# Four one-chunk instructions in place of one for each forget-gate and query weight sum on GpSimd

### What is the reference?

```python
def reference(x, ...):
    for l in range(DEPTH):                                  # DEPTH = 2
        h = rms_norm(x, norm_mix[l])                        # (1, 256, 1024)
        proj = h @ w_in[l]
        hq, hf, hi, hgate, aq, ak, av = jnp.split(proj, IN_SPLITS, axis=-1)   # 512 columns each
        y_hg = hgrn2_mixer(hq, hf, hi, hgate, lbs[l], hg_out_norm[l])
        y_att = dilated_attention_mixer(aq, ak, av, positions)
        x = x + jnp.concatenate([y_hg, y_att], axis=-1) @ w_out[l]
        x = x + memory_cross_attention(rms_norm(x, norm_cross[l]), ...)
        x = x + hierarchical_moe(rms_norm(x, norm_ffn[l]), ...)
    return rms_norm(x, norm_final)
```

### What does the change do?

Each of the eight weight sums (four in each layer) is written as four instructions, one for each chunk of 512 columns. The semaphore that tells of a finished sum is raised by the last of the four, and GpSimd waits for it after each sum, as before.

```diff
 
                 def h_weights(i, dst, one, two):
 
-                    minus(dst, one, two, ALU.subtract).then_inc(h_weight_sum, 1)
+                    for c in range(4):
+                        last = minus(dst[:, c, :], one[:, c, :], two[:, c, :], ALU.subtract)
+                    last.then_inc(h_weight_sum, 1)
                     pool.wait_ge(h_weight_sum, 4 * L + i)
```

### What does the profiler show before the change?

How to read it: one execution, slowest core, us unless ns; L and a number is a source line. 1 busy time by engine, 2 the same in 40 slices (tenths; PEclk the granted TensorE clock), 3 DMA queues, 4 the chain that set the end, 5 groups by cost and what they waited for, 6 DMA issues and landing times.

```text
span 986.9 us, 12300 instructions
## 1 busy us (share of the span) xinstructions
PE 959.2 (97%) x4968; PEld 530.1 (54%) x4968; DVE 516.1 (52%) x903; ACT 143.3 (15%) x343; POOL 135.4 (14%) x131
## 2 busy tenths in 40 slices
PE   8999999999999999999999999999999999999995
PEld 7668445669575454343334954465974433333332
DVE  2524486766553334332445676676656544444443
ACT  3202000411010111111112100041120111111012
POOL 3066132000010000000001943210000100000001
PEclk9999999999999999999999999999999999999999
DMA  9963301963379999999999360076396899999995
GB/s 353 425 255 129 129 1 32 398 256 115 142 278 383 419 423 419 421 422 420 421 421 421 141 256 1 1 305 257 132 360 268 333 422 420 420 420 421 421 415 225
DMA packets 45119, 293.65 MB, mean 298 GB/s; under 512 B 5504, under 2 KB 5760, under 8 KB 13312
## 3 DMA queue, kind: packets, MB, share of 16 engines
q1 hardware_dynamic: 38432, 266.88, 66.5%
q10 hardware_dynamic: 5472, 21.72, 5.6%
q0 software_dynamic: 1152, 4.19, 1.1%
HBM read 283.33 MB, written 9.44 MB: 297 GB/s over the span
## 4 chain that ended last, share of the span: by engine, by line
PE 90%; DVE 4%; DMA 3%; SPq 1%; POOL 1%; issue 1%; ACT 1%; POOLq 0%; DVEq 0%; ACTq 0%
PE bank L1088 21%; PE bank L1164 11%; PE bank L631 9%; PE bank L649 6%; PE bank L861 6%; PE bank L651 6%; PE bank L723 5%; PE bank L915 5%; PE bank L979 5%; PE bank L751 5%; DVE x L2090 3%; DMA ring<-in_w_experts 3%; PE bank L621 2%; PE bank L787 2%; PE bank L1122 1%; PE bank L933 1%
## 5 line engine op out<-in xcount | busy, mean ns | idle before, releaser
L1088 PE MATMUL bank<-ring,hT 128*64 128x512 f32 x704 | 181.4, 593 | 0.0
L1088 PEld LDWEIGHTS bank<-ring,hT 128*64 128x64 f32 x704 | 58.1, 137 | 91.1 <-issue 91.1
L631 PE MATMUL bank<-ring,hT 128*128 128x512 f32 x192 | 85.6, 599 | 0.0
L2125 DVE SCALAR_TENSOR_TENSOR y_low<-bank,wsm,y_high 128x512 fp32r<-128x512 f32 x32 | 24.0, 750 | 102.7 <-ACT y_high L1425 102.6
L1478 POOL TENSOR_TENSOR sm<-sm 128x1 f32<-128x1 f32 x4 | 0.8, 188 | 446.1 <-ACT both L1282 240.8
L631 PEld LDWEIGHTS bank<-ring,hT 128*128 128x128 f32 x192 | 35.5, 190 | 40.7 <-issue 40.2
L1164 PE MATMUL bank<-ring,xs 128*64 128x512 f32 x224 | 56.7, 595 | 0.0
L861 PE MATMUL bank<-ring,hT 128*128 128x512 f32 x128 | 56.3, 595 | 0.1
L1164 PE MATMUL bank<-ring,og 128*64 128x512 f32 x128 | 43.5, 596 | 1.4 <-DMA ring<-in_w_experts 1.3
L1088 PE MATMUL bank<-work,hT 128*64 128x512 f32 x96 | 42.4, 593 | 0.3 <-DMA work<-in_w_experts 0.3
L2090 DVE TENSOR_TENSOR x<-bank,x 128x512 f32<-128x512 f32 x64 | 40.2, 683 | 2.1 <-DVE x L2090 0.5
(11 more groups left out here) (321 smaller groups left out, 1675.7 us busy)
## 6 DMA issues: line engine op xcount, KB each, us to landing
ring<-in_w_experts SPq DMA_DIRECT2D x140, 1024.0 KB, 17.9
ring<-in_w_mix SPq DMA_DIRECT2D x60, 1024.0 KB, 16.9
work<-in_w_experts SPq DMA_DIRECT2D x20, 1024.0 KB, 16.0
late<-in_w_mix ACTq DMA_DIRECT2D x4, 2048.0 KB, 9.8
late<-in_w_experts SPq DMA_DIRECT2D x8, 1024.0 KB, 15.0
keys<-in_w_experts SPq DMA_DIRECT2D x8, 1024.0 KB, 19.8
both<-in_w_experts SPq DMA_DIRECT2D x8, 1024.0 KB, 24.1
ring<-in_w_experts SPq DMA_DIRECT2D x10, 512.0 KB, 16.4
```

The source lines that it names most:

```text
L631: last = nc.tensor.matmul(b[:, :], lhs[:, c, m * P:(m + 1) * P], w[:, c, :], start=(c == 0), stop=(c == C - 1))
L1088: last = nc.tensor.matmul(banks[2 + g][b2 * CAP:(b2 + 1) * CAP, :], rows_T_of(p)[:, c, b2 * CAP:(b2 + 1) * CAP], w, start=(c == 0), stop=( ...
```

### How fast was the old version?

| what | before |
|---|---|
| time, median of three runs | 988.55 us (988.45 to 990.0) |
| profiled execution: its time, its span | 988.73 us, 986.9 us |
| TensorE busy | 959.2 us (97%) |
| VectorE busy | 516.1 us (52%) |
| ScalarE busy | 143.3 us (15%) |
| GpSimd busy | 135.4 us (14%), 131 instructions |
| chain of waits that ended last: TensorE's share | 90% |
| the eight sums that the diff touches (L1508) | 36.8 us |

### What was expected?

TensorE was taken to bound the kernel; layer 2's second weight sum, ending at 553.4 to 554.2 us but wanted at 552.2, stalls it 1.2 to 2.0 us, less 0.2 already lost: 1.4 net, giving 989.9 us, range 988.4 to 991.1.

### Did it help?

The edit hardly moved the run time (+0.18%).

| | before | after |
|---|---|---|
| time, median of 22 runs each | 989.07 us (987.88 to 990.55) | 990.85 us (989.64 to 992.52) |
| ratio, with 95% interval | | 1.0018 (1.0012 to 1.0023) |
| profiled execution: time, span | 988.73 us, 986.9 us | 990.84 us, 989.0 us |
| GpSimd's three sums at the start, layer 1 | 13.70 us | 14.97 us |
| the same three, layer 2 | 14.39 us | 16.67 us |

A forecast was written before the change was run, and what follows sets the result against it.

The forecast's parts named there:

- Layer 1 hides it: Layer 1: the added GpSimd time is hidden, three sums ending near 66.8 us, before TensorE begins h_1 at 67.7 us.
- The fixed cost of a sum: GpSimd's weight sums: as four instructions with three more gaps, a sum takes about 5.3 us, against 4.57 us undisturbed.
- The token sums slip in between: Layer 2: VectorE's four token sums finish before GpSimd's second sum, each costing it about 0.35 us.
- The sum of it: Layer 2: GpSimd's second weight sum ends at 553.4 to 554.2 us, from 542.14 + 2 x 5.3 + 0.7 to 1.4.
- It reaches the end: After layer 2's h_6: the stall, 1.4 us net, reaches the kernel's end, as the transfers behind follow TensorE's releases.
- VectorE's gain is worth nothing: VectorE's token sums, layer 2: the time VectorE gains shortens nothing that TensorE waits for.
- The way to the other side: GpSimd's fixed costs overlap, VectorE's earlier sums remove TensorE's 0.2 us loss, time ends at 988.3 us; chance of faster 0.05.

### Why was the prediction right?

The change makes the kernel 0.18% slower (ratio 1.0018, interval 1.0012 to 1.0023; 989.07 to 990.85 us), and the cause is one wait. In layer 2 GpSimd's second weight sum ends 11.66 us after the first one began, 2.2 us later than before, and TensorE, which is busy 97% of the span, stands idle 1.63 us before the product `h_6` that reads it. With four instructions in only the first two sums of layer 2 the ratio was 1.0016; with four everywhere but there it was 0.9999, with 18 of the 24 extra instructions still in place. With the whole change and another product, one that needs no sum, put ahead of `h_6`, GpSimd was just as slow and the ratio was 0.9995 (0.9982 to 1.0009).

The forecast was 989.9 us, from a stall of 1.2 to 2.0 us before `h_6` that costs 1.4 us net. The mechanism was right. Of the 0.95 us by which the median lies above the forecast, 0.5 us is the base that it was counted from: 988.55 us in three runs of the kernel before, 989.07 us in 22. The other 0.4 us is the cost, 1.8 us in place of 1.4 us. The largest chance, 0.68, was given to a time within 0.2%; the ratio is inside that, but its interval reaches beyond. Point by point:

- *Layer 1 hides it.* Right. The three sums took 14.97 us in place of 13.70 and ended at 65.66 us, before the 68.29 us at which TensorE began the products.
- *The fixed cost of a sum.* Too high. Forecast 5.3 us against 4.57 us; measured 4.95 us against 4.52 us for an undisturbed one. The forecast added three gaps of 0.07 us to four durations of 1.297 us, which is 5.4 us and not 5.3. But in the trace GpSimd instructions that don't wait for each other overlap a little: within a sum of layer 1 each began 1.22 or 1.23 us after the one ahead of it, with durations of 1.26 to 1.27 us. Two sums cost about 0.85 us more and not 1.5 us.
- *The token sums slip in between.* Right, and they cost more than thought. Beside instructions of 2048 columns a token sum took up to 4.90 us; beside those of 512 columns it took 1.65 us. Each lengthened the GpSimd instruction behind it by 0.3 to 0.5 us, where the forecast had 0.35 us, and all four now fall within the first two sums, where it was one before. That is about 1.35 of the 2.2 us. For two of the four an experiment shows it: with VectorE holding them back until the second weight sum was done, the wait fell from 1.63 to 0.85 us. For the other two it is read from the trace.
- *The sum of it.* The second sum was forecast to end 11.3 to 12 us after the first began and ended after 11.66 us. That it came out in the middle is partly luck: the fixed cost was put too high and the token sums too low, and the two nearly cancelled.
- *It reaches the end.* Right. TensorE needed 1.67 us more from `h_1` to `h_4` of layer 2 (24.42 against 22.75 us), and the time moved by 1.8 us. The third and fourth sums of layer 2 ended later too (the fourth took 4.95 us in place of 4.52), but TensorE did not wait for them.
- *VectorE's gain is worth nothing.* Right. It was busy 7.2 us less, and TensorE gained nothing by it, as `h_6` now waits for GpSimd.
- *The way to the other side*, by which GpSimd's instructions overlap their fixed cost, the earlier token sums save the 0.2 us that TensorE lost before `h_6`, and the time ends at 988.3 us. Half of it held. The fixed cost did overlap, but not by enough to have the sum ready. The 0.2 us is saved only where another product goes ahead of `h_6`: there TensorE took 22.54 us from the start of `h_1` to that of `h_4`, against 22.75 us before.

The Trainium skill, "SBUF — State Buffer", section "Who interferes with whom", says that a VectorE instruction with two SBUF inputs contends with a GpSimd instruction that reads SBUF; it calls the port pair that they share an exclusive lock, and lets issue order decide who blocks. The traces agree for VectorE: a token sum took 0.69 us alone and 4.90 us beside a long weight sum. GpSimd's instruction grew by less than a whole VectorE instruction: by 0.3 to 0.5 us for one of 0.69 us.

### What carries over to other kernels?

Before cutting an off-path engine's instruction into pieces, find which consumer takes its result soonest and how much slack it has: here 0.5 us of slack decided, in one of two layers (the second weight sum ended at 551.60 us and TensorE wanted it at about 552.1 us), and GpSimd's 14% busy time said nothing. Where two engines hold each other up, short pieces move waiting time from one to the other; ask which of the two the bottleneck waits for next. If the pieces are wanted anyway, give the late result slack by putting independent work ahead of it, as the product that needs no sum did here (ratio 0.9995).

### What did the runs show of the hardware?

A VectorE instruction with one SBUF input was held in the same way. The +1 on the gate's 128x1024 block took 3.96 us before, 4.56 us with the change, and 0.70 us with the first two sums of layer 2 left whole. It depends on where a GpSimd instruction happens to end: in all six traces it ended 0.55 to 0.58 us behind the GpSimd instruction in which it began. These are the two, in the timeline of the kernel with the first two sums of layer 2 left whole:

```profile
564.81 4.52 POOL L1543 TENSOR_TENSOR ring<-ring 128x2048 f32<-128x2048 f32 x1
...
569.21 0.70 DVE L1744 TENSOR_SCALAR work<-work 128x1024 f32<-128x1024 f32 x1 [0.70 <-ACT work L1330]
```

and in the timeline of the kernel after:

```profile
570.58 4.52 POOL L1542 TENSOR_TENSOR ring<-ring 128x2048 f32<-128x2048 f32 x1
...
571.10 4.56 DVE L1741 TENSOR_SCALAR work<-work 128x1024 f32<-128x1024 f32 x1 [0.70 <-ACT work L1330]
```

In the first it comes 0.12 us before the running GpSimd instruction ends (569.33 us) and is done in 0.70 us; in the second it comes 4.0 us before that (575.10 us) and ends 0.56 us behind it. No wait of TensorE is put down to either.

VectorE instructions that read one operand from PSUM and one from SBUF were not held. This row is from the timeline of the kernel before, where GpSimd's first sum of layer 2 began at 542.14 us:

```profile
541.89 2.48 DVE L1705 TENSOR_TENSOR hT<-bank,gains 128x512 f32<-128x512 f32 x4
```

The four took 0.62 us each, with GpSimd's sum beside them for all but the first 0.25 us.
